# Prompt attention by pairs of heads: next pair's scores first, the query halves moved ahead of the second turn and of the values

### What does this kernel compute?

```
s = einsum('bnqkgd,bnskd->bnkgqs', qg, k) * HEAD_DIM ** -0.5
s = where(valid, s + bias, NEG)
m = maximum(max(s), sink)
p = exp(s - m)
p = p / (sum(p) + exp(sink - m))
o = einsum('bnkgqs,bnskd->bnqkgd', p, v)
```

### What was edited?

Only the order of TensorE's pieces in the loop over pairs changes. No instruction is added or taken away, and the other engines' lists stay as they are.

```
 for p in range(KD):
-    turn(2 * p)
     if p + 1 < KD:
         scores(p + 1)
-    turn(2 * p + 1)
+    turn(2 * p)
     if p + 2 < KD:
         q_half(p + 2, 1)
+    turn(2 * p + 1)
+    if p + 3 < KD:
+        q_half(p + 3, 0)
     if p == KD - 1:
         sample_scores(0)
     values(p)
-    if p + 3 < KD:
-        q_half(p + 3, 0)
```

### What does the profiler show before the change?

The page is one execution under the profiler, slowest core; times in us unless marked ns, Lnnn a source line. Parts: engine busy times, 40 slices in busy tenths (PEclk is TensorE's granted clock), DMA queues, the critical chain, the costliest instruction groups (busy, mean ns, idle before and its releaser), DMA issues.

```text
span 1960.8 us, 35201 instructions
## 1 busy us (share of the span) xinstructions
PE 1925.9 (98%) x14489; PEld 1907.3 (97%) x14489; DVE 1400.4 (71%) x2055; ACT 960.7 (49%) x1507; POOL 133.2 (7%) x167
## 2 busy tenths in 40 slices
PE   6999999999999999999999999999998999999998
PEld 6999999999999999999999999999997999999997
DVE  7768658668878678478687685685675885765864
ACT  7535335437766345245464353354465662542542
POOL 0000000002200000000010000000110000000000
PEclk9999999999999999999999999999999999999998
DMA  5536345322224365355334452553110353643531
GB/s 174 159 119 181 105 140 159 100 76 86 83 88 144 109 178 146 103 162 150 111 101 136 148 161 87 151 172 118 64 55 14 116 146 117 175 125 122 160 118 57
DMA packets 80207, 241.12 MB, mean 123 GB/s; under 512 B 9104, under 2 KB 15536, under 8 KB 80032
## 3 DMA queue, kind: packets, MB, share of 16 engines
q1 hardware_dynamic: 65152, 188.31, 27.6%
q0 software_dynamic: 13312, 48.66, 12.9%
q10 hardware_dynamic: 1584, 1.90, 0.3%
HBM read 190.52 MB, written 3.69 MB: 99 GB/s over the span
## 4 chain that ended last, share of the span: by engine, by line
PE 93%; DVE 3%; ACT 2%; issue 1%; DMA 0%; POOL 0%; POOLq 0%; ACTq 0%; DVEq 0%
PE ps L609 49%; PE ps L582 37%; PE ps L894 2%; PE ps L981 1%; PE ps L853 1%; PE ps L831 1%; PE ps L869 1%; DVE w_lo L1486 0%; DVE gw_f L1821 0%; DVE rstd L1738 0%; PE ps L708 0%; DMA x<-xT 0%; ACT xs_hi L1199 0%; DVE gw L1486 0%; DVE xs_lo L1486 0%
## 5 line engine op out<-in xcount | busy, mean ns | idle before, releaser
L609 PE MATMUL ps<-xs_hi,gw 128*128 128x288 f32 x4928 | 993.6, 295 | 16.6 <-DVE gw L1486 15.2
L609 PEld LDWEIGHTS ps<-xs_hi,gw 128*128 128x128 f32 x4928 | 793.9, 188 | 19.1 <-DVE gw L1486 16.7
L609 PE MATMUL ps<-xs_lo,gw 128*128 128x288 f32 x2464 | 727.6, 295 | 0.0
L1486 DVE TENSOR_TENSOR gw<-raw,gw 128x1024 fp32r<-128x1024 f32 (+1 forms) x352 | 382.1, 1090 | 120.9 <-ACT gw L1046 64.9
L609 PEld LDWEIGHTS ps<-xs_lo,gw 128*128 128x128 f32 x2464 | 463.0, 188 | 0.3
L582 PE MATMUL ps<-act_hi,w_hi 128*128 128x288 f32 x1648 | 352.7, 296 | 0.7 <-DVE w_lo L1486 0.7
L582 PE MATMUL ps<-act_lo,w_hi 128*128 128x288 f32 x1648 | 352.6, 296 | 0.0
L582 PE MATMUL ps<-act_hi,w_lo 128*128 128x288 f32 x1648 | 352.5, 295 | 0.0
L1035 ACT ACTIVATE w_hi<-raw 128x1024 fp32r<-128x1024 f32 (+1 forms) x140 | 141.1, 1008 | 350.2 <-PE ps L582 346.5
L582 PEld LDWEIGHTS ps<-act_hi,w_hi 128*128 128x128 f32 x1648 | 265.3, 189 | 0.9 <-issue 0.9
L582 PEld LDWEIGHTS ps<-act_lo,w_hi 128*128 128x128 f32 x1648 | 265.4, 189 | 0.0
(11 more groups left out here) (218 smaller groups left out, 2166.1 us busy)
## 6 DMA issues: line engine op xcount, KB each, us to landing
raw<-w_gu SPq DMA_DIRECT2D x176, 512.0 KB, 4.1
raw<-raw POOLq DMA_DIRECT2D x87, 512.0 KB, 4.5
raw<-w_gu SPq DMA_DIRECT2D x87, 256.0 KB, 4.5
raw<-w_dn SPq DMA_DIRECT2D x32, 512.0 KB, 3.7
raw<-w_dn SPq DMA_DIRECT2D x32, 384.0 KB, 3.2
raw<-w_dn SPq DMA_DIRECT2D x32, 320.0 KB, 2.9
raw<-w_rec SPq DMA_DIRECT2D x20, 512.0 KB, 3.3
raw<-w_dn SPq DMA_DIRECT2D x32, 192.0 KB, 3.1
```

Source lines behind the costliest of these rows:

```text
L609: ins = nc.tensor.matmul(ps[:, bank, 0:HT], gv(wt, w)[:, 0, p * P:(p + 1) * P], xb(xt, p, b)[:, 0, :], start=start and i == n == 0, stop=s ...
L1486: nc.vector.tensor_tensor(out, a, b, ALU.subtract).then_inc(made, 1)
```

### How fast was the old version?

| what | value |
|---|---|
| runs | 1960.63, 1961.59, 1964.65 us; median 1961.59 |
| profiled execution | 1962.85 us, span of instructions 1960.8 us, 2.05 us around it |
| mean granted TensorE clock | 0.995 |
| PE busy | 1925.9 us, 98% of the span |
| VectorE, ScalarE busy | 1400.4 us (71%), 960.7 us (49%) |
| attention by pairs | from about 1400 to 1491 us in the span |

### What was expected?

TensorE alone was taken to set the rounds; with two waits opened, 5.3 us for five rounds, less 0.77 for the first turn, plus 2.45 in the tail gave 7.0 us slower, 1968.6 us, range 1964.9 to 1972.3.

### Did it help?

Change in run time: +0.36%.

| | before | changed |
|---|---|---|
| median of six runs | 1962.93 us (1960.63 to 1964.93) | 1969.34 us (1968.64 to 1973.70) |
| ratio | 1 | 1.0036, 95% interval 1.0025 to 1.0046 |
| profiled execution, span | 1962.85 us, 1960.8 us | 1968.66 us, 1966.6 us |

The change makes the kernel 0.36% slower, about 7 us by the ratio; the medians differ by 6.4.

A forecast was written before the change was run, and what follows sets the result against it.

The forecast's parts named there:

- Rounds set by TensorE alone become a loop through three engines: Loop over pairs: rounds of 11.65 us become 12.71, closing through TensorE, VectorE and ScalarE, 1.06 more in five rounds.
- The two waits: TensorE each round: first query half waits about 0.2 us for second half's reading, second half 0.9 for first half's.
- both restarts: TensorE starting again on an idle array after each query-half wait: 0.22 us each, from a turn of 0.99 against 0.77.
- the upper bound: Slow end of the forecast: restart 0.31, hand-overs of 0.1, rounds 13.1, more low clock in the tail: 1972.3 us.
- The first turn ahead of the first second half: Start of the loop: the first second half no longer stands behind this turn, so 0.77 us goes.
- The last second half: End of the loop's query halves: five rounds' loss of 5.3 less 0.77, so it ends 4.5 us later.
- The tail: From last second half to last turn: 16.18 us against 13.73, 2.45 more keeping the clock loss, 1.8 more without.
- The total: Whole kernel: 5.3 - 0.77 + 2.45 = 7.0 us slower, 1968.6 us; forecast with both waits open, chance 0.80.
- Behind the last turn nothing changes: After the last turn, turn(15), nothing changes order, so no further change in time was counted.
- Hidden waits: Rival: VectorE and ScalarE have slack, rounds stay 11.65 us and only the tail grows, 1963.3 us; chance 0.08.
- Faster: Rival: earlier scores let the last pairs' maxima and exponentials start earlier, tail waits go, 1954.6 us; chance 0.05.
- The clock: Rival: granted clock falls in the rounds' waits, about 1.7 us in each of five, 8.5 more, 1977 us; chance 0.07.

The follow-up runs named there:

- e3: Changed kernel with VectorE reading out the first query half ahead of the output's rest and the weight's low part: 1966.57 us, ratio 1.0016.
- e4: Changed kernel with one more subtraction, same values to the same place, ahead of each low part on VectorE: 1981.51 us, ratio 1.0097.
- e5: Control: kernel before with the same extra subtraction ahead of each low part on VectorE: 1965.06 us, ratio 1.0005.
- e7: Changed kernel with the first query half put back behind the values, the rest of the change kept: 1969.10 us, ratio 1.0029.
- e6: Changed kernel's order for pairs 0 to 4, order of the kernel before for pairs 5 to 7: 1968.24 us, ratio 1.0023.
- e1: Kernel before with one edit, the next pair's scores moved ahead of both turns: 1970.12 us, ratio 1.0037.
- e2: Kernel before with one edit, the first query half moved ahead of the values: 1969.04 us, ratio 1.0034.
- e8: Changed kernel with VectorE reading the first query half earlier, and the order of before for pairs 5 to 7: 1964.99 us, ratio 1.0013.

### Why was the prediction right, point by point?

- *Rounds set by TensorE alone become a loop through three engines.* Right, and tested from both sides: less in the chain gives shorter rounds (e3), more gives longer ones (e4) while the old order doesn't notice (e5). Forecast 12.71, measured 12.76 in the first round and 12.88 or 12.89 in the next.
- *The two waits.* Forecast 0.2 and 0.9 us of standing still; shown 0.3 and 0.6. The 0.9 doesn't follow from the forecast's own terms: TensorE's pieces with both restarts are 0.77 + 3.10 + 1.68 + 1.72 + 0.91 + 3.74 = 11.92, so 12.71 leaves 0.8 of standing still, 0.2 and 0.6. The sum of the round was nearly right, and of its terms the hand-over after the sample part was too small, 0.14 where 0.04 was taken; the second half takes 3.80 where 3.74 was. That is a restart of 0.28 against 3.52; the 0.31 of the upper bound is shown by no run.
- *The first turn ahead of the first second half.* Forecast 0.77 earlier; 15.30 from the first scores to the end of tile 2's second half before, 14.55 after: 0.75.
- *The last second half.* Forecast 4.5 us late, measured 5.1: five times the 0.12 by which the round was too short (12.83 on average from the end of one second half to the next).
- *The tail.* Forecast 1.8 more without and 2.45 with a loss to the clock. Measured 1.79, and the clock stayed at 1.00 throughout. That I would keep the loss of before was the step that failed, by 0.66. The rest of the path was right: without the loss it gives 15.5 and the changed kernel and e7 show 15.52; with it 16.18, and e3, of the same order there, shows 16.19. At the full clock on both sides the tail costs 15.52 - 13.05 (e6) = 2.47.
- *The total.* Forecast 7.0, measured 6.9 for loop and tail. This close it is by luck: the loop was forecast 0.6 too short and the tail, by the clock, 0.66 too long.
- *Behind the last turn nothing changes.* By the trace 2.1 us came back there: from the last turn to the end 473.5 before, 471.4 after. In the kernel before, the first product of the next stage ran at a granted clock of 0.57 from 1496 to 1500; in the changed one no stretch of that stage is under 1.00. Up to the second weight tile's product (L981 again, behind the first turns of the sample tokens) that stage gives back 1.0; the other 1.1 lies further on, and 1.0 had been lost before the first scores (1399.96 against 1400.97). Both are within what runs of one kernel differ by (4.3 us before).
- *The rivals.* Hidden waits: ruled out by the rounds. Faster: the first maximum of pair 7 does not wait for scores, and scores(7) themselves now wait 1.2 us for exponentials. The clock: at 0.3 and 0.6 us of waits it stays at 1.00 in every round; it does fall in e4, where the waits are up to 0.5 and 1.9 us. The Trainium skill's rule ("TensorE: Matmul & The Clock Gate", A second HAM failure mode: psum-queue depth-cycling), that frequent short pauses between groups of matmuls can make the clock swing, agrees with the trace of e4 (1.5 us lost per stretch at 1.2 GHz) and not with that of the change.

### What carries over to other kernels?

Before a piece of work is moved forward on the engine that bounds a loop, ask what it stood behind and what stood behind it: in this loop each piece covered another engine's answer, so the change, e1, e2 and e7 cost about the same 6 to 7 us, each by other waits. Close the loop through the other engines' in-order lists from one use of a shared buffer to the next; if it is longer than the busy time of a round, as 12.89 is against 11.97 here, idle time on those engines won't help. The cheap cure is then on the other engine: reading the buffer out ahead of the instructions that wait gave back 4.3 of 5.1 us in the loop.

### What was not expected of the hardware?

The granted clock fell to 1.2 GHz in two of four rounds of e4, every other one, with about 2.2 us of idle TensorE in a round of 14.15, and in none of the changed kernel's with 0.9 us in 12.89. And the tail keeps the full clock in some traces (changed, e1, e6, e7, e8) and loses it in others with similar waits (before, e2, e3, e4, e5). The order alone doesn't decide it: e3 and the changed kernel have the same order there, 0.66 from 1484 to 1488 in one and 1.00 throughout in the other. Executions of the kernel before differ as well: of the 31 taken with e5 to e8, four at a mean granted clock of 0.993 took 1964.5 to 1965.1 us and three at 0.997 took 1961.4 to 1961.6. With one trace for each kernel, what decides it in the tail stays open.
